# Hi and lo weight products of a chunk in two runs each, in place of alternating; one offset in place of two

## The diff under test

For the layouts M and S, `parts_apart` goes. `half_M` (with `halves_apart`) and the new `half_S` return two functions, one that issues the half's eight 512-column hi matmuls (`rounded`, behind `hi_ready`) and one that issues its eight 256-column lo matmuls (`remaining`, behind `lo_ready`). `chunk_in_runs` calls them for both halves of a chunk: in even chunks 16 hi and then 16 lo, in odd chunks 16 lo and then 16 hi. `w_used` is raised for both halves in the second of the two runs. The first block of each `w_up` keeps its order. The offsets of hi and lo become one: 16 (`OFF_LINE`) in the first pair of the second `w_in` and in its narrow rest, 0 elsewhere. Operands, sizes and counts of all matmuls, roundings, subtractions and transfers stay.

```diff
@@ -175,35 +175,26 @@
 
 def slot_offsets():
 
-    by_layout = {"W": ({"in1": (0, 32), "in2": (16, 48)}), "M": (48, 0), "S": (48, 0)}
-    wanted = {}
-    for name in RUNS:
-        for a, b, layout in RUNS[name]:
-            for i in range(a, b):
-                first = 2 * PH[name].pairs[i].m0
-                if layout == "W":
-                    for hh in (*range(first, first + 16), 2 * PH[name].rest, 2 * PH[name].rest + 1):
-                        wanted[hh] = by_layout[layout][name]
-                elif layout != "T":
-                    for hh in range(first + (8 if layout == "M" and i == 0 else 0), first + 16):
-                        wanted[hh] = by_layout[layout]
-    hi, lo = [], []
+    shifted = {2 * PH["in2"].rest + n for n in range(2)}
+    first = 2 * PH["in2"].pairs[0].m0
+    shifted.update(range(first, first + 16))
+    offsets = []
     for hh in range(2 * len(RAW_OF) + 4):
-        behind = hh % HL_SLOTS and hh - 1 not in APART
-        for n, offsets in enumerate((hi, lo)):
-            offsets.append(wanted[hh][n] if hh in wanted else NEXT_PERIOD if behind and offsets[hh - 1] and hh - 1 not in RESTS else 0)
-    return hi, lo
-
-
-RESTS = {2 * PH[name].rest + n for name in ("in1", "in2") for n in range(2)}
-HI_OFFSET, LO_OFFSET = slot_offsets()
+        if hh in shifted:
+            offsets.append(OFF_LINE)
+        else:
+            offsets.append(NEXT_PERIOD if hh % HL_SLOTS and offsets[hh - 1] and hh - 1 not in APART else 0)
+    return offsets
+
+
+OFFSET = slot_offsets()
 
 
 def slot_used_by(hh):
 
     own = hh - 2 * HL_SLOTS if hh - HL_SLOTS in APART else hh - HL_SLOTS
     after = hh - 3 - HL_SLOTS if hh - 3 in APART else hh - 3
-    into_next = hh % HL_SLOTS < HL_SLOTS - 1 and any(offsets[hh] > offsets[after] for offsets in (HI_OFFSET, LO_OFFSET))
+    into_next = hh % HL_SLOTS < HL_SLOTS - 1 and OFFSET[hh] > OFFSET[after]
     return max(own, after) if into_next else own
 
 
@@ -259,14 +250,14 @@
 
             if hh in APART:
                 return region_r[:, APART[hh] + cols.start:APART[hh] + cols.stop]
-            at = HALF * (hh % HL_SLOTS) + HI_OFFSET[hh]
+            at = HALF * (hh % HL_SLOTS) + OFFSET[hh]
             return w_hi[:, at + cols.start:at + cols.stop]
 
         def lo_of(hh, cols=slice(0, HALF)):
 
             if hh in APART:
                 return region_r[:, APART[hh] + HALF + cols.start:APART[hh] + HALF + cols.stop]
-            at = HALF * (hh % HL_SLOTS) + LO_OFFSET[hh]
+            at = HALF * (hh % HL_SLOTS) + OFFSET[hh]
             return w_lo[:, at + cols.start:at + cols.stop]
 
         def main(g):
@@ -2138,12 +2129,14 @@
                 pe.wait_ge(*low)
                 four(hi_of, 1)
 
-            def half_M(dst, hh, kts, first, last, r, a=a_hl, bank_free=None, pair_done=None):
+            def half_M(dst, hh, kts, first, last, r, a=a_hl, bank_free=None, pair_done=None, halves_apart=False):
 
                 def columns(kk, ft):
                     return slice(kk * BLOCK + ft * P, kk * BLOCK + (ft + 1) * P)
 
                 def rounded():
+                    if halves_apart:
+                        pe.wait_ge(hi_ready, hh + 1 + 16 * r)
                     tiles = [(kk, ft) for kk in range(len(kts)) for ft in range(4)]
                     if bank_free:
                         tiles.sort(key=lambda tile: tile[1] == 3)
@@ -2174,23 +2167,51 @@
                                       start=False, stop=False, skip_group_check=True)
                     return mm
 
+                if halves_apart:
+                    return rounded, remaining
                 if hh % 2 == 0:
                     rounded()
                     return remaining()
                 remaining()
                 return rounded()
 
-            def parts_apart(dst, hh, kts, width, first, last, r=0, a=a_hl):
-
-                pe.wait_ge(lo_ready, hh + 1 + 16 * r)
-                for kk, kt in enumerate(kts):
-                    for ft in range(width // P):
-                        wc = slice(kk * width + ft * P, kk * width + (ft + 1) * P)
-                        both, low_part = dst[:, BLOCK * ft:BLOCK * (ft + 1)], dst[:, BLOCK * ft + S:BLOCK * (ft + 1)]
-                        mmul(both, hi_of(hh, wc), a[:, kt, :, :].rearrange("p l s -> p (l s)"), start=first and kk == 0, stop=False,
-                             skip_group_check=True)
-                        mm = mmul(low_part, lo_of(hh, wc), a[:, kt, 0, :], start=False, stop=last and kk == len(kts) - 1, skip_group_check=True)
-                return mm
+            def half_S(dst, hh, kts, first, last):
+
+                def columns(kk, ft):
+                    return slice(kk * S + ft * P, kk * S + (ft + 1) * P)
+
+                def rounded():
+                    pe.wait_ge(hi_ready, hh + 1)
+                    for kk, kt in enumerate(kts):
+                        for ft in range(2):
+                            mm = mmul(dst[:, BLOCK * ft:BLOCK * (ft + 1)], hi_of(hh, columns(kk, ft)),
+                                      a_hl[:, kt, :, :].rearrange("p l s -> p (l s)"), start=first and kk == 0,
+                                      stop=last and kk == len(kts) - 1, skip_group_check=True)
+                    return mm
+
+                def remaining():
+                    pe.wait_ge(lo_ready, hh + 1)
+                    for kk, kt in enumerate(kts):
+                        for ft in range(2):
+                            mm = mmul(dst[:, BLOCK * ft + S:BLOCK * (ft + 1)], lo_of(hh, columns(kk, ft)), a_hi[:, kt, :],
+                                      start=False, stop=False, skip_group_check=True)
+                    return mm
+
+                return rounded, remaining
+
+            def chunk_in_runs(c, parts):
+
+                (rounded0, remaining0), (rounded1, remaining1) = parts
+                if c % 2 == 0:
+                    rounded0()
+                    rounded1()
+                    remaining0().then_inc(w_used, 1)
+                    remaining1().then_inc(w_used, 1)
+                else:
+                    remaining0()
+                    remaining1()
+                    rounded0().then_inc(w_used, 1)
+                    rounded1().then_inc(w_used, 1)
 
             def by_tokens(name, pair):
 
@@ -2242,18 +2263,19 @@
                                 hh = 2 * (pair.m0 + 4 * blk + c)
                                 if layout == "S" and c == 2:
                                     pe.wait_ge(epi_done, b)
-                                if name == "up1" and i0 == 1 and blk == 0:
-                                    pe.wait_ge(act_ready, 8 * (f + i0) + 2 * c + 2)
+                                parts = []
                                 for half in range(2):
                                     if layout == "S":
                                         kts = [2 * KC * (c % 2) + KC * half + kk for kk in range(KC)]
-                                        mm = parts_apart(main(c // 2), hh + half, kts, S, c % 2 + half == 0, c % 2 + half == 2)
-                                    else:
-                                        kts = [KC * K_ORDER[name][c] + 2 * half + kk for kk in range(2)]
-                                        early = name == "up1" and i0 == 0
-                                        mm = parts_apart(quad(blk), hh + half, kts, BLOCK, c + half == 0, c == BLOCK_CHUNKS - 1 and half == 1, r,
-                                                         a_raw_up if early else a_hl)
-                                    mm.then_inc(w_used, 1)
+                                        parts.append(half_S(main(c // 2), hh + half, kts, c % 2 + half == 0, c % 2 + half == 2))
+                                        continue
+                                    kts = [KC * K_ORDER[name][c] + 2 * half + kk for kk in range(2)]
+                                    early = name == "up1" and i0 == 0
+                                    parts.append(half_M(quad(blk), hh + half, kts, c + half == 0, c == BLOCK_CHUNKS - 1 and half == 1, r,
+                                                        a_raw_up if early else a_hl, halves_apart=True))
+                                if name == "up1" and i0 == 1 and blk == 0:
+                                    pe.wait_ge(act_ready, 8 * (f + i0) + 2 * c + 2)
+                                chunk_in_runs(c, parts)
                                 if between:
                                     between(8 * i0 + 4 * blk + c)
                                 continue
```

## What the kernel has to compute

```python
D_MODEL, SEQ, D_FF = 2048, 256, 5632

def conv_ffn(h, w_up, conv_w, conv_b, w_down):      # block 1; block 2 is alike
    up = h @ w_up                                   # 2048 x 11264
    up_p = jnp.pad(up, ((0, 0), (CONV_WIDTH - 1, 0), (0, 0)))
    c = conv_b + sum(conv_w[j] * up_p[:, j:j + S] for j in range(CONV_WIDTH))
    gate, val = jnp.split(c, 2, axis=-1)
    return (jax.nn.silu(gate) * val) @ w_down

def first_block(x, ...):
    z = rmsnorm(x, attn_norm_g) @ w_in
    ...
    x = x + jnp.concatenate([y_pool, y_attn], axis=-1) @ w_out
    return x + conv_ffn(rmsnorm(x, ffn_norm_g), w_up, conv_w, conv_b, w_down)

def second_block(x, c, w_mod, ...):
    mod = (silu(c) @ w_mod + b_mod)                 # six rows of 2048
    ...
```

## Baseline

| what | value |
|---|---|
| device time, median of 3 | 2195.09 us (2194.97 to 2195.37) |
| profiled execution, its own time | 2194.97 us |
| its span | 2192.8 us |
| TensorE matmul (PE) busy | 2182.5 us (100%), 11,916 matmuls |
| TensorE weight load (PEld) busy | 1890.0 us (86%) |
| VectorE (DVE) busy | 1621.5 us (74%) |
| ScalarE (ACT) busy | 1161.5 us (53%) |
| granted TensorE clock | 0.999 of full speed |
| DMA | 517.24 MB, mean 236 GB/s |

### Its profile

The page is one execution under the profiler, slowest core; times in us unless marked ns, Lnnn a source line. Parts: engine busy times, 40 slices in busy tenths (PEclk is TensorE's granted clock), DMA queues, the critical chain, the costliest instruction groups (busy, mean ns, idle before and its releaser), DMA issues.

```text
span 2192.8 us, 31578 instructions
## 1 busy us (share of the span) xinstructions
PE 2182.5 (100%) x11916; PEld 1890.0 (86%) x11916; DVE 1621.5 (74%) x1917; ACT 1161.5 (53%) x1466; POOL 68.0 (3%) x47
## 2 busy tenths in 40 slices
PE   9999999999999999999999999999999999999999
PEld 9888888888888888888898888888888888888887
DVE  8779676888888877667766767787888666675555
ACT  6554546655555554444646555565555555554444
POOL 0004200000000000000000200000000000000000
PEclk9999999999999999999999999999999999999999
DMA  8767476678888876878575556757887655555553
GB/s 325 277 204 248 135 279 240 198 271 297 283 292 288 293 243 238 299 270 305 193 267 180 184 173 189 271 212 250 288 287 251 229 192 193 194 193 198 195 193 116
DMA packets 208136, 517.24 MB, mean 236 GB/s; under 512 B 12320, under 2 KB 46624, under 8 KB 183856
## 3 DMA queue, kind: packets, MB, share of 16 engines
q1 hardware_dynamic: 203200, 513.38, 67.6%
q10 hardware_dynamic: 4848, 2.65, 0.4%
HBM read 513.88 MB, written 2.11 MB: 235 GB/s over the span
## 4 chain that ended last, share of the span: by engine, by line
PE 95%; DVE 2%; ACT 1%; DMA 0%; issue 0%; SPq 0%; ACTq 0%; DVEq 0%
PE ps L2190 32%; PE ps L2192 16%; PE ps L2076 14%; PE ps L2077 14%; PE ps L2078 14%; PE ps L2164 1%; DVE w_lo L1223 1%; PE ps L2173 1%; DMA raw<-in_w_in 0%; PE ps L2579 0%; ACT w_hi L607 0%; DVE raw L1243 0%; PE ps L2435 0%; PE ps L2361 0%; PE ps L2358 0%
## 5 line engine op out<-in xcount | busy, mean ns | idle before, releaser
L1223 DVE TENSOR_TENSOR w_lo<-raw,w_hi 128x1024 fp32r<-128x1024 f32 x757 | 934.2, 1246 | 514.2 <-ACT w_hi L607 513.3
L607 ACT ACTIVATE w_hi<-raw 128x1024 fp32r<-128x1024 f32 x757 | 795.3, 1058 | 834.7 <-PE ps L2192 415.9
L2190 PE MATMUL ps<-a_hl,w_hi 128*128 128x512 f32 x3136 | 1068.2, 389 | 1.7 <-DVE w_lo L1223 1.7
L2192 PE MATMUL ps<-a_hl,w_lo 128*128 128x256 f32 x3136 | 865.7, 276 | 0.0
L2190 PEld LDWEIGHTS ps<-a_hl,w_hi 128*128 128x128 f32 x3136 | 588.6, 188 | 124.1 <-issue 2.3
L2192 PEld LDWEIGHTS ps<-a_hl,w_lo 128*128 128x128 f32 x3136 | 588.6, 188 | 0.1
L2076 PE MATMUL ps<-w_hi,a_hl 128*128 128x512 f32 x1216 | 475.4, 391 | 0.0
L2078 PE MATMUL ps<-w_hi,a_hl 128*128 128x512 f32 x1216 | 473.2, 389 | 0.0
L2077 PE MATMUL ps<-w_lo,a_hl 128*128 128x512 f32 x1216 | 473.2, 389 | 0.0
L2076 PEld LDWEIGHTS ps<-w_hi,a_hl 128*128 128x128 f32 x1216 | 228.3, 188 | 48.0 <-issue 0.7
L2078 PEld LDWEIGHTS ps<-w_hi,a_hl 128*128 128x128 f32 x1216 | 228.2, 188 | 47.5
(11 more groups left out here) (273 smaller groups left out, 1302.8 us busy)
## 6 DMA issues: line engine op xcount, KB each, us to landing
raw<-in_w_up SPq DMA_DIRECT2D x176, 1024.0 KB, 5.1
raw<-in_w_mod SPq DMA_DIRECT2D x96, 1024.0 KB, 5.4
raw<-in_w_down SPq DMA_DIRECT2D x88, 1024.0 KB, 5.0
raw<-in_w_in SPq DMA_DIRECT2D x86, 1024.0 KB, 5.4
raw<-in_w_out SPq DMA_DIRECT2D x32, 1024.0 KB, 6.4
x<-in_x SPq DMA_DIRECT2D x2, 1024.0 KB, 8.0
region<-gate_rows ACTq DMA_DIRECT2D x2, 1024.0 KB, 8.5
out_x<-x SPq DMA_DIRECT2D x8, 256.0 KB, 2.2
```

What stands on the lines that cost most here:

```text
L607: nc.scalar.activation(hi_of(hh), raw[:, n % RAW_SLOTS, half * HALF:(half + 1) * HALF], ACT.Copy).then_inc(hi_ready, 1)
L1223: v.tensor_tensor(lo_of(hh), raw[:, n % RAW_SLOTS, half * HALF:(half + 1) * HALF], hi_of(hh).bitcast(F32), ALU.subtract).then_inc(lo_ready, 1)
L2190: mmul(both, hi_of(hh, wc), a[:, kt, :, :].rearrange("p l s -> p (l s)"), start=first and kk == 0, stop=False, skip_group_check=True)
L2192: mm = mmul(low_part, lo_of(hh, wc), a[:, kt, 0, :], start=False, stop=last and kk == len(kts) - 1, skip_group_check=True)
```

## Measured

New time over old: 1.0098, so slower.

The changed kernel takes 2216.74 us (median; 2216.43 to 2217.27) against 2195.23 us before (2194.97 to 2195.65): 21.5 us more, a ratio of 1.0098 with a 95% interval of 1.0081 to 1.0115. The prediction said 2219 us, within 2209 to 2233 us, and slower; the time lies in the range.

A forecast was written before the change was run, and what follows sets the result against it. The prediction took TensorE alone, by the distance between its matmul starts, to bound the changed part. To 2195 us it added 23 us for runs and 1 us for stalls: 2219 us, range 2209 to 2233 us.

The forecast's parts named there:

- The bound: Where the change acts, TensorE alone sets the time (idle 1.7 us in all), so distances between matmul starts count.
- The main term: 3,136 pairs and 64 more: 32 pairs take 11.11 us in runs against 10.88 us alternating, 23 us more in all.
- The block that the prediction read: First block of the first w_up, already in runs, without offsets: 16 hi in 3.65 us, 16 lo in 1.92 us.
- small terms: 1 us for stalls, and nothing for the one offset in the W layout, within a few us either way.
- stalls: Slots come back later in a chunk and odd chunks want both lo halves within their first microsecond: 1 us added.
- The strongest rival: Runs of 32 keep lo matmuls at 0.113 us, a cost of the offsets going away: 2190 us; chance of faster 0.06.

## Afterwards

### Why the prediction was right, and what it left out

The change set the hi and the lo matmuls of a chunk in runs in place of alternating, and put hi and lo tiles at one place, 0, in place of 48 and 0 (elements from the start of their slots). It cost 21.5 us (2216.74 against 2195.23 us).

**The bound was right.** The prediction said that TensorE alone sets the time there, so that the distance between starts is what counts. TensorE had no new wait in the changed stages (0.0 us of idle time ahead of their main groups), and the growth of the span by stage, 9.7 and 9.8 us in the two `w_up`, is what the distances give: 42 times 32 pairs at 0.23 us is 9.7.

**The main term was right.** The prediction took 11.11 us for 32 pairs in runs from a block of the kernel before that already ran in this order, against 10.88 us alternating. The changed kernel shows 11.11 us. That is the main cause of the measured outcome: a lo matmul of 256 columns takes 0.1197 us in a run (3.83 us for 32) instead of 0.1133 us, 6.4 ns more, over 3,200 of them 20 us; a hi matmul of 512 columns takes 0.2275 instead of 0.2267 us, which adds under 3 us. The single distances to the next start, in the trace of the changed kernel, show where this sits. In a run of 32 lo the first, behind a hi matmul, takes 113 to 114 ns and the others 119 to 120. Of 32 hi the first five, behind a lo run, take 228 to 236 ns and the others 226 to 227. The block that the prediction read has the same distances; it was a good witness because it had the order and also the place of the changed kernel. Its runs are of 16, and the prediction's step from twice 5.57 us to 11.11 us, for half as many switches, fits as well: one switch from hi to lo and back costs about 0.02 us by these distances.

**The sum was 2.3 us high, and its small terms were off.** The prediction added 23 us for the runs and 1 us for stalls. Stalls did not come; one went. In the S pair of the first `w_in` the kernel before idled for 1.7 us in two waits for lo tiles, the longer one here, and the changed kernel has no such wait:

```profile
176.70 0.47 PE L2190 MATMUL ps<-a_hl,w_hi 128*128 128x512 f32 x1 [1.09 <-DVE w_lo L1223]
```

By the same rate this pair pays about 0.9 us for its runs (four times 32 pairs), and in the changed kernel it starts 0.7 us later (154.4 instead of 153.7 us). By their sizes the three cancel: both kernels start the first `w_up` at 355.2 us. The W pair of the second `w_in`, which the prediction took as nothing, cost 1.1 us. With these the profiled execution comes to 23.3 us more; the median of the other executions lies 1.5 us below it, and that difference stays open.

**What the prediction left out is the place of the tiles.** It put the whole loss down to the order, took the new offset as nothing in the W layout (the first pair of each `w_in`) and gave it no term in the layouts whose order changes. With the order alone changed, and the old offsets, the kernel took 2220.69 us, 25 us more: there 32 lo take 3.82 us with their tiles at 0, as in the changed kernel, so for the lo matmuls the order was the right part, and the new place then gives 4 us back, as 32 hi take 7.28 instead of 7.33 us. With the offsets alone changed, and the old alternating order, it took 2234.43 us, 39 us more: the pair went from 0.340 to 0.353 us. So the 0.340 us that the prediction called the price of alternating is the price of alternating with hi at 48 and lo at 0, and given one place at 0 the runs are worth 18 us rather than a loss. The prediction came out right because it compared the two combinations as they stood; that 39 us hung on the places of the alternating kernel it did not see.

**The strongest rival fell, but had a grain in it.** The prediction's other side was that the runs keep a lo matmul at 0.113 us and the kernel ends at 2190 us. Lo matmuls in runs were tried with tiles at 0, 32 and 48, at 0 and 48 in turn, bank by bank, and from two tensors in turn: 0.1175 to 0.120 us in all of them, and never under 2212.5 us. The place does move them, by 2 ns each and by 5 us of the kernel's time, not by the 20 us that the rival needed.

**What stays open** is why a lo matmul in a run pays 4 to 6 ns. That it is a 256-column matmul behind another one is not enough. In the W layout of the kernel before all matmuls have 256 columns, two with a hi tile and one with a lo tile in turn, and they start 0.113 us apart; but there the same tile is loaded twice in a row. Nor is it always needed: with lo tiles at 48 in the runs the first lo matmul, behind a hi one, already takes 117 to 118 ns, like those behind it. The order of the destinations and of the moving tiles, the tensor and the places tried do not explain the surcharge. Nor do the other engines at work: between 420 and 830 us of the changed kernel a lo matmul behind another one takes 119.9 to 120.0 ns on average both while VectorE or ScalarE works and while it does not. The place of the moving tiles against the weight tiles was not varied. The Trainium skill, "TensorE: Matmul & The Clock Gate", section "Back-to-back issue gap", says that in a stream of weight loads and matmuls the spacing is set by both. The runs agree as far as that goes: with the same matmuls in the same order, the place of the loaded tiles alone moved the pair from 0.340 to 0.353 us. The same section gives about 131 ns for 512 columns in such a stream; here they took 227, and the measurement decides.

### What to carry to other kernels

Where TensorE is busy all the time, read the distance between starts in a stretch that already has the new order and the new addresses; a stretch that shares only the order is a worse witness (7.33 us for 32 hi at 48, 7.28 at 0). Before putting a loss down to one part of a change, ask what else differs between the two stretches: here the parts alone cost 39 and 25 us and together 21.5. If stationary tiles of two kinds alternate, try different places for them within the padding: here 48 and 0 in place of 0 and 0 was worth 39 us, more than the 18 us that runs were worth at one place. A change of the order calls for trying the places again, and the other way round.

### What the runs showed of the hardware that was not expected

The place of a stationary tile changes the time of the matmul stream around it: 0.340 us for a pair with hi at 48 and lo at 0 elements, 0.349 with both at 48, 0.353 with both at 0. The Trainium skill, "TensorE: Matmul & The Clock Gate", section "Step-by-step: what each phase is for", holds that loading the next tile's weights takes no SBUF read bandwidth from the running matmul. By that alone one would not look at the places. In M and S these three kernels run the same matmuls in the same order and differ only in the places of the tiles, so the place is not free; by which mechanism is not shown.

With one place for both kinds, the same code can also run at two speeds. In the W pair of the second `w_in`, with hi and lo at 16, the changed kernel's matmuls start 0.118 us apart for most of the pair (first fence: 0.35 us for three), while in the kernel with the old order and the new offsets, which has the same code and places there, they start 0.113 us apart (second fence: 0.34 us for three):

```profile
1121.87 0.28 PE L2067 MATMUL ps<-a_hl,w_hi 128*128 128x256 f32 x1
...
1122.22 0.28 PE L2067 MATMUL ps<-a_hl,w_hi 128*128 128x256 f32 x1
1122.34 0.28 PE L2068 MATMUL ps<-a_hl,w_hi 128*128 128x256 f32 x1
1122.45 0.28 PE L2069 MATMUL ps<-a_hl,w_lo 128*128 128x256 f32 x1
1122.57 0.28 PE L2067 MATMUL ps<-a_hl,w_hi 128*128 128x256 f32 x1
```

```profile
1114.73 0.28 PE L2067 MATMUL ps<-a_hl,w_hi 128*128 128x256 f32 x1
...
1115.07 0.28 PE L2067 MATMUL ps<-a_hl,w_hi 128*128 128x256 f32 x1
1115.18 0.28 PE L2068 MATMUL ps<-a_hl,w_hi 128*128 128x256 f32 x1
1115.30 0.28 PE L2069 MATMUL ps<-a_hl,w_lo 128*128 128x256 f32 x1
1115.41 0.28 PE L2067 MATMUL ps<-a_hl,w_hi 128*128 128x256 f32 x1
```

That is the 1.1 us of the W pair in the changed kernel's profile. In the W pair of the first `w_in`, with both at 0, it is the other way round. There the kernel with the old order runs at 0.118 us from the start, and the changed one at 0.113 us until about 18 us from the start of its span and then at 0.118; from about 36 us on both run at 0.113 until close to the end. So the speed can change inside one pair of one execution. In the nine kernels with two places in W, the distance is 0.113 us through the middle of both pairs, but for single larger gaps. What decides between the two speeds was not found.
